# Last expert pair's scatter in fp32r halves, one-pass channel sums of the second block's first norm, and a reordered first dense chunk, in a two-block fp32 network on one core

## The edit

- The last pair's scatter takes `yy` split into `yyh` and `yyl` (fp32r, each 128x1024) and the one-hot as fp32r `t1r`: two fp32r matmuls for each channel tile in place of one plain fp32 matmul. ScalarE makes `yyh` behind each column group, VectorE makes `yyl` (`yy_rest`).
- The scatter of the last column group moves behind the first quarter of chunk N2's high part. Chunk N2 runs all its high-weight passes first, then the passes with the rest of the weight, and waits for `lo` only there. VectorE, no longer ScalarE, makes `hi` of this chunk.
- One set of squares is made in place of two. The weights of the sums are `wrg`, 32 columns of which the first is ones and the second the squared final gain (plus epsilon), so one matmul gives both sums, for 128 tokens each. The factors then lie in two rows of each 32-partition strip; `pick` and `pick2` spread them.
- Some semaphores are merged (`part_hi`, `part_lo`) with the same meaning elsewhere in the kernel.

```diff
-        rr = at("rr", [P, 256], F32, B + 26)
         r1 = at("r1", [P, SEQ], F32, B + 28)
         sw = [at(f"sw{j}", [P, 1280], F32, B + (40, 26)[j]) for j in range(2)]
         sel = at("sel", [P, RH, P], F32, B + 46)
         sqs = at("sqs", [P, KD, SEQ], F32, B + 57)
-        sqt = [at(f"sqt{j}", [P, 6 - 4 * j, SEQ], F32, (B + 32, B + 51)[j]) for j in range(2)]
+        pick2 = at("pick2", [P, P], F32, B + 32)
+        yyh = at("yyh", [P, D], F32R, B + 8)
+        yyl = at("yyl", [P, D], F32R, B + 12)
+        t1r = at("t1r", [P, SEQ], F32R, B + 53)
...
         def chunk_mms(pe, n, bank, k0, nk, ah, al, token_major=False, opens=True, closes=True, by_tile=None, each=None,
+                      after={}, lo_behind=False):
...
+            if lo_behind:
+                for part in range(2):
+                    if part == 1:
+                        pe.wait_ge(sem("lo_done"), n + 1)
+                    for kk in range(nk):
+                        if part == 0:
+                            pe.wait_ge(sem(by_tile[0]), by_tile[1] + kk)
+                        for m in range(4):
+                            mm = one(part, m, kk)
+                        if (part, kk) in after:
+                            after[part, kk]()
+            elif by_tile:
...
+        def last_scatter(pe, q):
+
+            if q == 0:
+                pe.wait_ge(sem("t1_done"), NE // 2 + 1)
+            pe.wait_ge(sem("part_lo"), KD + q + 1)
+            for m in (2 * q, 2 * q + 1):
+                if m >= 2:
+                    pe.wait_ge(sem("sc_taken"), KD * (NE // 2) + min(m, 6))
+                pe.matmul(ps[:, scatter_bank(m), :], yyh[:, m * P:(m + 1) * P], t1r[:], start=True, stop=False)
+                pe.matmul(ps[:, scatter_bank(m), :], yyl[:, m * P:(m + 1) * P], t1r[:], start=False, stop=True) \
+                    .then_inc(sem("sc_ps"), 1)
...
-                        last_scatter(q - 1)
...
-                last_scatter(3)
-
-            def last_scatter(q):
-
-                if q == 0:
-                    pe.wait_ge(sem("t1_done"), NE // 2 + 1)
-                pe.wait_ge(sem("yy_done"), YLAST + 2 * (q + 1))
-                for m in (2 * q, 2 * q + 1):
-                    if m >= 2:
-                        pe.wait_ge(sem("sc_taken"), KD * (NE // 2) + min(m, 6))
-                    pe.matmul(ps[:, scatter_bank(m), :], yy[:, m * P:(m + 1) * P], t1[:], start=True, stop=True) \
-                        .then_inc(sem("sc_ps"), 1)
-
+                        last_scatter(pe, q - 1)
...
-            act.wait_ge(sem("gss_done"), 1)
-            a(gss, gss, ACT.Sqrt).then_inc(sem("gss_done"), 1)
...
+                            act.wait_ge(sem("yy_done"), YLAST + 2 * (q + 1))
+                            a(yyh[:, 256 * q:256 * q + 256], yy[:, 256 * q:256 * q + 256], ACT.Copy).then_inc(sem("part_hi"), 1)
                             if 1 <= q < 3:
                                 new_tile(act, 2 * q - 2)
                                 new_tile(act, 2 * q - 1)
-                        make_hi(act, NEXP)
...
-            ts(gss, gss, EPS, None, ALU.add).then_inc(sem("gss_done"), 1)
-            L(dve.memset(sm[:, 2:3], EPS))
-            dve.memset(sm[64:P, 2:3], EPS * EPS)
+            L(ts(gss, gss, EPS, None, ALU.add))
+            second = cst[:, C_Q + 1:C_Q + 2]
+            dve.tensor_copy(pick2[:], second.to_broadcast([P, P]))
+            ts(sm[:, 2:3], second, -EPS, EPS, ALU.mult, ALU.add)
+            L(ts(sm[:, 3:4], second, EPS * EPS, None, ALU.mult))
+            tt(sm[:, 2:3], sm[:, 2:3], sm[:, 3:4], ALU.add)
+            L(dve.memset(wrg[:], 0.0))
+            dve.memset(wrg[:, :, 0:1], 1.0)
+            dve.tensor_copy(wrg[:, :, 1:2], gss.unsqueeze(2)).then_inc(sem("gss_done"), 1)
...
+            def yy_rest(q):
+
+                dve.wait_ge(sem("part_hi"), 6 + q + 1)
+                o = slice(256 * q, 256 * q + 256)
+                tt(yyl[:, o], yy[:, o], yyh[:, o].bitcast(F32), ALU.subtract).then_inc(sem("part_lo"), 1)
+
+            yy_rest(0)
+            yy_rest(1)
+            for m in range(2):
                 add_last(m)
-                if m % 2:
-                    new_rest(m - 1)
-                    new_rest(m)
-            for m in range(4, KD):
-                if m == 6:
-                    make_lo(dve, NEXP)
+            for m in range(2):
+                new_rest(m)
+            yy_rest(2)
+            for m in range(2, 4):
+                add_last(m)
+            arrived(dve, NEXP, None)
+            dve.tensor_copy(hi[0][:], raw[:, raw_slot(NEXP), :]).then_inc(sem("hi_done"), 1)
+            for m in range(2, 4):
+                new_rest(m)
+            for m in range(4, 6):
+                add_last(m)
+            yy_rest(3)
+            make_lo(dve, NEXP)
+            for m in range(6, KD):
                 add_last(m)
             for m in range(4, KD):
                 new_rest(m)
...
-            for j, g in enumerate((None, gss)):
-                act.activation(squared(j, m), xt[:, m, :], ACT.Square, scale=1.0 if g is None else g[:, m:m + 1]) \
-                    .then_inc(sem("nrm_sq"), 1)
-
-        def squared(j, k):
-
-            return sqs[:, k, :] if j == 0 else sqt[k // 6][:, k % 6, :]
+            act.activation(sqs[:, m, :], xt[:, m, :], ACT.Square).then_inc(sem("nrm_sq"), 2)
 
         def second_pe(pe):
 
-            chunk_mms(pe, N2, PP, 0, 4, xh, xl, closes=False, by_tile=("xl_done", KD + 1))
+            chunk_mms(pe, N2, PP, 0, 4, xh, xl, closes=False, by_tile=("xl_done", KD + 1), lo_behind=True,
+                      after={(0, 0): lambda: last_scatter(pe, 3)})
             pe.wait_ge(sem("sc_taken"), SCS - 1)
+            pe.wait_ge(sem("gss_done"), 1)
             for k in range(KD):
-                for j in range(2):
-                    pe.wait_ge(sem("nrm_sq"), 2 * KD + 2 * k + j + 1)
-                    for half in range(2):
-                        q = 2 * j + half
-                        mm = pe.matmul(ps[32 * q:32 * q + 32, YB, 0:256], ones[:, 0:32],
-                                       squared(j, k)[:, 256 * half:256 * half + 256], start=(k == 0), stop=(k == KD - 1))
+                pe.wait_ge(sem("nrm_sq"), 2 * KD + 2 * k + 2)
+                for t in range(NT):
+                    mm = pe.matmul(strip(YB, t), wrg[:, k, :], sqs[:, k, t * P:(t + 1) * P], start=(k == 0), stop=(k == KD - 1))
             mm.then_inc(sem("nrm_ps"), 1)
 
             def spread_two():
                 pe.wait_ge(sem("rms_step"), 1)
-                for q in range(4):
-                    pe.matmul(ps[:, QQ + q, 256:512], pick[32 * q:32 * q + 32], rr[32 * q:32 * q + 32], start=True, stop=True)
-                for b in range(2):
-                    mm = pe.transpose(ps[:, QQ + 1, b * P:(b + 1) * P], rr[:, b * P:(b + 1) * P], ident)
-                mm.then_inc(sem("rt_ps"), 1)
+                for j, row in enumerate((pick, pick2)):
+                    for t in range(NT):
+                        pe.matmul(ps[:, QQ + t, 256 + P * j:256 + P * (j + 1)], row[32 * t:32 * t + 32, :],
+                                  rs[0][32 * t:32 * t + 32], start=True, stop=True)
+                pe.transpose(ps[:, QQ + 1, 0:P], rs[0], ident).then_inc(sem("rt_ps"), 1)
 
...
-            a(rr[:], ps[:, YB, 0:256], ACT.Sqrt, scale=1.0 / D, bias=sm[:, 2:3]).then_inc(sem("nrm_rms"), 1)
+            a(rs[0], ps[:, YB, 0:P], ACT.Sqrt, scale=1.0 / D, bias=sm[:, 2:3]).then_inc(sem("nrm_rms"), 1)
             make_hi(act, N2 + 3)
             act.wait_ge(sem("rt_ps"), 2)
-            for j, dst in ((2, r12), (0, r1)):
-                a(dst[:].rearrange("p (b c) -> p b c", b=2), ps[:, QQ + j:QQ + j + 2, 256:512], ACT.Copy) \
+            for j, dst in ((1, r12), (0, r1)):
+                a(dst[:].rearrange("p (t c) -> p t c", t=NT), ps[:, QQ:QQ + 4, 256 + P * j:256 + P * (j + 1)], ACT.Copy) \
                     .then_inc(sem("rms_step"), 1)
-            a(rtok.rearrange("p (h b) -> p h b", h=2),
-              ps[:, QQ + 1, 0:256].rearrange("p (b c) -> p c b", b=2)[:, 64:P:32, :], ACT.Copy).then_inc(sem("rt_done"), 1)
+            a(rtok, ps[:, QQ + 1, 1:P:32], ACT.Copy).then_inc(sem("rt_done"), 1)
             make_hi(act, N2 + 4)
 
...
-            dve.reciprocal(rr[:], rr[:]).then_inc(sem("rms_step"), 1)
+            dve.reciprocal(rs[0], rs[0]).then_inc(sem("rms_step"), 1)
```

More of the change, by code:

```diff
@@ L461, in chunk_mms @@
         def chunk_mms(pe, n, bank, k0, nk, ah, al, token_major=False, opens=True, closes=True, by_tile=None, each=None,
-                      after={}):
+                      after={}, lo_behind=False):
             slot = ring(n)[0]
@@ L481, in chunk_mms @@
             pe.wait_ge(sem("hi_done"), n + 1)
-            if by_tile:
+            if lo_behind:
[10 more added lines that the diff above has]
+            elif by_tile:
                 pe.wait_ge(sem("lo_done"), n + 1)
@@ L742, in first_pe @@
             pe.wait_ge(sem("mrg_a"), 8)
-            pe.wait_ge(sem("mh_done"), 4)
```

(34 more changed lines are left out.)

## The program it belongs to

```python
def expert_choice_ffn(h, w_router, w_gate, w_up, w_down):    # 16 experts, 64 tokens each, width 2048
    ...
    y = (y * gate[..., None]).astype(h.dtype)
    seg = (idx + ...).reshape(-1)
    out = jax.ops.segment_sum(y.reshape(-1, dm), seg, num_segments=bn * seq)
...
        x = x + expert_choice_ffn(h2, ...).astype(x.dtype)
    return rms_norm(x, final_g)                               # first block ends
...
    h = x                                                     # second block
        u = rms_norm_2(h, norm1_gain[l])                      # mean of squares over channels, + 1e-6
        proj = u @ w_in[l].astype(dt)
```

## The kernel as it stood

| | before |
|---|---|
| time, median of 3 runs (lowest to highest) | 1845.58 us (1843.11 to 1845.61) |
| the profiled execution's own time, and its span | 1845.74 us, 1844.0 us |
| PE busy, share of the span | 1712.5 us, 93% |
| PEld busy | 1044.9 us, 57% |
| DVE busy | 656.8 us, 36% |
| ACT busy | 447.3 us, 24% |
| HBM read | 487.49 MB, 266 GB/s over the span |

### One profiled run, no edit

How to read it: one execution, slowest core, us unless ns; L and a number is a source line. 1 busy time by engine, 2 the same in 40 slices (tenths; PEclk the granted TensorE clock), 3 DMA queues, 4 the chain that set the end, 5 groups by cost and what they waited for, 6 DMA issues and landing times. The chain is left out here.

```text
span 1844.0 us, 20531 instructions
## 1 busy us (share of the span) xinstructions
PE 1712.5 (93%) x8653; PEld 1044.9 (57%) x8653; DVE 656.8 (36%) x911; ACT 447.3 (24%) x561; POOL 0.2 (0%) x4
## 2 busy tenths in 40 slices
PE   7999997999897988979979889799999999999998
PEld 6888874343332423324324243277778888888886
DVE  8985633111010110100101001057645565645745
ACT  5434321010010100001001010065333433423333
POOL 0000000000000000000000000000000000000000
PEclk9999998999999999999999999999999999999999
DMA  6234437999999999999999999970412223222311
GB/s 201 93 114 173 162 132 311 431 427 427 428 429 427 429 429 427 430 429 427 430 428 428 430 427 426 428 274 12 161 68 83 78 93 112 92 91 91 114 46 46
DMA packets 75050, 492.55 MB, mean 267 GB/s; under 512 B 7408, under 2 KB 11504, under 8 KB 49904
## 3 DMA queue, kind: packets, MB, share of 16 engines
q1 hardware_dynamic: 74992, 491.71, 66.0%
HBM read 487.49 MB, written 2.10 MB: 266 GB/s over the span
## 5 line engine op out<-in xcount | busy, mean ns | idle before, releaser
L1248 PE MATMUL ps<-xs,xe 128*64 128x512 f32 x2048 | 459.8, 596 | 65.5 <-DMA xs<-w_up 34.8
L1248 PEld LDWEIGHTS ps<-xs,xe 128*64 128x64 f32 x2048 | 141.3, 137 | 376.5 <-issue 263.6
L1260 PE MATMUL ps<-xs,hidT 128*64 128x512 f32 x960 | 215.4, 596 | 11.7 <-DMA xs<-w_down 7.6
L423 DVE TENSOR_TENSOR lo<-raw,hi 128x2048 fp32r<-128x2048 f32 x72 | 162.7, 2259 | 150.0 <-ACT hi L414 146.8
L1513 DVE TENSOR_TENSOR hid<-hid,ps 128x512 f32<-128x512 f32 x32 | 20.6, 684 | 517.3 <-PE ps L1248 517.3
L414 ACT ACTIVATE hi<-raw 128x2048 fp32r<-128x2048 f32 x72 | 136.0, 1889 | 183.8 <-PE ps L453 93.9
L477 PE MATMUL ps<-xh,hi 128*128 128x512 f32 x416 | 164.9, 396 | 2.3 <-issue 1.3
L477 PE MATMUL ps<-xl,hi 128*128 128x512 f32 x416 | 162.2, 390 | 0.0
L453 PE MATMUL ps<-xh,hi 128*128 128x512 f32 x384 | 150.2, 391 | 1.4 <-DVE xt L2092 1.2
L453 PE MATMUL ps<-xl,hi 128*128 128x512 f32 x384 | 149.4, 389 | 0.0
L1260 PEld LDWEIGHTS ps<-xs,hidT 128*64 128x64 f32 x960 | 68.7, 136 | 137.3 <-issue 113.0
(11 more groups left out here) (440 smaller groups left out, 1783.4 us busy)
## 6 DMA issues: line engine op xcount, KB each, us to landing
xs<-w_up SPq DMA_DIRECT2D x64, 2048.0 KB, 32.8
xs<-w_gate SPq DMA_DIRECT2D x64, 2048.0 KB, 32.0
xs<-w_down SPq DMA_DIRECT2D x60, 2048.0 KB, 31.4
raw<-w_in SPq DMA_DIRECT2D x24, 1024.0 KB, 7.3
raw<-ffn_up_w SPq DMA_DIRECT2D x24, 1024.0 KB, 5.1
raw<-ffn_down_w SPq DMA_DIRECT2D x12, 1024.0 KB, 5.0
raw<-w_out SPq DMA_DIRECT2D x8, 1024.0 KB, 5.0
xs<-w_down_q SPq DMA_DIRECT2D x2, 2048.0 KB, 35.4
```

Of the source, the lines that this page charges most:

```text
L423: dve.tensor_tensor(lo[slot][:, 0:size], raw[:, raw_slot(n), 0:size], hi[slot][:, 0:size].bitcast(F32), ALU.subtract).then_inc(sem("lo_don ...
L1248: mm = pe.matmul(ps[64 * half:64 * half + 64, bank + b, :], xe[:, k, CAP * u:CAP * (u + 1)], xs[n % NXS][:, f:f + 512], start=(k == 0), st ...
L1260: mm = pe.matmul(ps[64 * nn:64 * nn + 64, YB, :], hidT[:, 4 * (c % 2) + kk, CAP * half:CAP * (half + 1)], xs[n % NXS][:, kk * D + nn * 512 ...
```

## Measured

The kernel needs nearly the same time, 0.32% less.

| | before | after |
|---|---|---|
| time, median of 10 runs each (lowest to highest) | 1844.42 us (1843.11 to 1845.61) | 1839.13 us (1837.32 to 1841.05) |
| ratio after to before, 95% interval | | 0.9968 (0.9960 to 0.9976) |
| the profiled execution's own time, and its span | 1845.74, 1844.0 us | 1839.69, 1837.9 us |
| PE busy | 1712.5 us | 1706.2 us |
| ACT busy | 447.3 us | 440.3 us |

The account below looks back on a forecast made before the run. TensorE was taken to bound the kernel where the change acts. Terms of -4.1 (scatter), -1.8 (sums), -0.1 (factors) and +0.6 (gap) sum to -5.4 us; with 0.2 us of slack, 1840.4 us was forecast, range 1838.0 to 1843.2.

Parts of the forecast that it names:

- TensorE bounds the kernel there: Last expert's down projection to input projection's end: TensorE matmuls run back to back, one 1.27 us gap; shortening should reach the end.
- The scatter in two fp32r passes: Last expert's scatter: a pair becomes four fp32r passes of 0.24 us; all four pairs take 3.8 us, 4.1 us less.
- The sums: Channel sums before chunk N2+1, filling 3.6 us: half the squares are streamed, so 1.8 us less.
- The worry that the weight loads: Channel sums: if weight loads, whose number stays, set the pace, the gain is less than 1.8 us.
- Spreading the factors: Spreading the factors of the sums: one transpose less, 0.1 us less.
- The gap: TensorE's wait before chunk N2: it changes place, 1.5 to 2 us of gaps replace 1.27, giving back 0.6 us.
- VectorE's copy: Chunk N2's high part: VectorE makes it after nine other operations, for at most about 2.3 us.
- The late arrival of the first weight chunk: Weight chunk VectorE copies ahead of the additions: arriving late, it could hold TensorE 6 us more, about 1846 us; slower: 0.04.

## Review

### Why the prediction was right, and where its terms were off

The main cause of the 5.3 us: TensorE had 5.1 us less to do (3.3 for the scatter, 1.7 for the sums, 0.1 for the factors) in a stretch in which the end waits for TensorE, and the reordering kept that from becoming a wait and took about 0.9 us off the old one. Two runs show it. With the old order put back and everything else of the change kept, the kernel took 1844.11 us, ratio 0.9997 (0.9987 to 1.0007) to the kernel before, which had a median of 1844.74 us in 25 executions beside these runs: no gain clear of noise was left. Of the 5.0 us by which it is above the changed kernel, falls of TensorE's clock took 1.5 us in the stretch and about 1.6 behind it in the profiled execution. With the scatter put back in plain fp32 and the order kept it took 1841.00 us, ratio 0.9979 (0.9970 to 0.9989).

The stretch from the last expert's down projection to the input projection's third chunk was 50.21 us before and 44.17 after. With the cheaper sums in all four kernels, the other two parts make a square (each stretch from one profiled execution, the ratios of the whole time from 10):

| stretch, us (ratio to before) | old order | new order |
|---|---|---|
| scatter in plain fp32 | 48.41 (0.9995) | 46.70 (0.9979) |
| scatter in fp32r halves | 48.81 (0.9997) | 44.17 (0.9968) |

Alone, the order took 1.71 us off and the fp32r scatter added 0.40; together they took 4.24 off. In the old order the start of the first dense chunk is set by a row of ScalarE and VectorE (the last expert output, the 1.9 us high part of the weight, the 2.3 us rest): it came 5.23 us after the end of the down projection with the plain scatter (1215.13 to 1220.36) and 5.54 with the fast one (1212.28 to 1217.82). So the last two scatters were hidden behind that row, and the only gain, 1.44 us of the first two (18.25 to 16.81 us until the end of the down projection), was eaten: 0.31 by the later start and 1.53 by TensorE's clock, which fell to its lower level behind the wait. Without the clock's part the fast scatter would have been worth 1.1 us in the old order, against 2.53 in the new one. The medians, 1843.75 us with the sums alone and 1844.11 with the fast scatter added, are too close to each other to show it.

Step by step:

- TensorE bounds the kernel there and what its queue loses reaches the end: right. 6.04 us of the stretch stand beside 6.1 us of the profiled spans, and the rest of the kernel behind it took the same time within 0.1 us.
- The scatter in two fp32r passes, forecast 4.1 us less (7.9 to 3.8): right in kind, too large. The four scatters took 7.8 us before (5.2 us from the start of the last two to the first dense matmul hold the 1.27 us gap, and the first two took 1.92 and 1.91) and 1.13, 1.30, 1.03 and 1.04 after, 3.3 us less. The forecast took a pass at 0.24 us from a long row of them; here the first matmul of a row of four, behind another kind of matmul or behind a wait, runs 0.33 to 0.34 us to the next. The second scatter's 1.30 us hold a wait for data: the last column group's weights were issued at 1175.3 and landed 35.2 us later, at 1210.5, and the projection started at 1210.58. The Trainium skill (FP8 and Floating Point Precision, TensorE Precision Notes) puts true fp32 at four passes through the array; the trace agrees, 1.92 us for two plain fp32 matmuls being about eight passes of 0.23 to 0.24.
- The sums, forecast 1.8 us less: right, 1.70 (3.59 to 1.89). The worry that the weight loads, whose number stayed, would set the pace was empty here: half the columns took 0.53 of the time.
- Spreading the factors, forecast 0.1 us less: 0.84 to 0.74 us, right.
- The gap, forecast to grow from 1.27 to 1.5 to 2 us and give 0.6 back: this step was wrong, in sign too. The prediction took the new order for a cost, and without it the stretch was 4.64 us longer, 1.5 of that by the clock. The gap shrank to 0.23 us by the row, 0.40 us by what the first quarter of the chunk took (2.22 us, where eight passes take 1.82), with the rest of the chunk nothing lost; the term was 0.9 to 1.0 us of gain, not 0.6 of loss. Two sizes were missed. VectorE's copy was taken at up to 2.3 us, as much as the subtraction of two operands on the same tile (2.29), and took 1.23. And the first quarter of the dense chunk, 1.8 us of matmuls, stood between the third scatter and the last, and covered most of VectorE's two additions and its last rest. The Trainium skill (VectorE: DVE Perf Modes, The perf-mode tier table) gives 1227 ns for an fp32 copy of 2048 elements in SBUF and 2293 ns for a two-tensor operation; the trace agrees on both, 1.23 and 2.29 us.
- The two misses, 0.8 us too much for the scatter and 1.5 to 1.6 us too little for the gap, partly cancel: the forecast sum was 5.4 us, the stretch gave 6.04 and the medians 5.3. That the total was nearer than its terms is luck. The forecast time of 1840.4 us also starts from 1845.58 us, the median of three executions, where ten gave 1844.42; from that the same sum gives 1839.2, beside 1839.13 measured.
- The late arrival of the first weight chunk, named as the strongest way to the other side: it happened, but small. VectorE waited 1.10 us for it and TensorE's own 1.8 us of work before the last scatter left 0.23 to 0.40 us of it and of VectorE's row to be seen. With the copy moved back to ScalarE the high part was ready 20.0 us into the stretch instead of 17.2, TensorE waited 1.97 us and the stretch was 45.92 us, 1.75 more.

No run moved the weights' landing. By the rows VectorE had no pause from the landing at 1213.35 to the end of the last rest at 1217.43, and the third scatter was through by 1215.4, before VectorE's additions of it began at 1215.8. So we estimate that a landing 0.4 us earlier would have closed the wait that is left.

### What to carry to other kernels

Before shortening an engine's work, ask what else ends at the same place: here a row of two other engines stood level with the last two scatters, so in the old order the faster scatter showed no gain. In the new order the same passes were worth 2.5 us: there the copy is on the engine that does it sooner, the wait is split (the high part first, the rest only where it is read), and the last scatter stands behind work that is ready. Of these only the copy's place was measured by itself (1.75 us). Price a copy by a copy of the same kind and not by a subtraction on the same tile. A gap that a speedup opens can cost more than its length, so look at the granted clock behind it, in the whole run and not only in the stretch that was changed.

### What the runs showed of the hardware

- In the kernel with the old order and the fast scatter TensorE stood still for 0.65 us, worked for 1.2 us and stood still for 2.48 us by the rows; its granted clock was 0.94 in the 3 us from 1215, 0.50 (1.2 GHz) from 1218 to 1220 and 0.74 from 1220 to 1222, and passes followed each other by 0.43 us instead of 0.23. It cost 1.5 us. The Trainium skill (TensorE: Matmul & The Clock Gate, What's actually happening) says that the array's clock is held at half when the engine has been idle; the 0.50 agrees.
- The length of one gap does not decide it. Gaps of 1.27 us (before), 1.28 us (sums alone) and 1.97 us (high part on ScalarE), one execution each, left the clock at 1.00. Later, near 1330 us, all six kernels have the same wait of 1.84 us for VectorE: in four of them the eight matmuls behind it took 2.42 us, in the two others (old order; high part on ScalarE) 3.74 and 4.11 us, at a granted clock down to 0.57 and 0.54. That cost about 1.6 us of the whole time in each of the two. Why it fell there and not in the others isn't shown.
- Plain fp32 matmuls of 128 columns on four 32-column strips of the array, each with weight loads of its own, ran 32 (64 records) in 1.89 us, 59 ns for each; 256-column ones took 3.59 us for as many.
